# Dense products in token spans of 240 and 280, the high weights streaming both parts of the first span at once

### Which function is being tuned?

```python
def cross_attn(h, mk, mv, w_xq, xq_norm, w_xo):
    q = rmsnorm((h @ w_xq).reshape(b, t, X_HEADS, X_HEAD), xq_norm)
    ...
    return o @ w_xo

def swiglu(h, w_gu, w_down):
    gu = h @ w_gu
    return (jax.nn.silu(gu[..., :FF]) * gu[..., FF:]) @ w_down

def reference(...):
    for i in range(DEPTH):
        ...        # o = mixer(rmsnorm(x)): cols = h @ w_in, two head groups, concatenated @ w_out
        xp = xp + o
        mk, mv = memory_kv(mem_prompt, mem_norm[i], w_xkv[i], xk_norm[i])
        xp = xp + cross_attn(rmsnorm(xp, norm_cross[i]), mk, mv, w_xq[i], xq_norm[i], w_xo[i])
        xp = xp + swiglu(rmsnorm(xp, norm_ffn[i]), w_gu[i], w_down[i])
        ...        # the same for xs, the sample tokens
```

### Which lines change?

The second span grows to 280 tokens and the first shrinks to 240. High and low parts of the activations now lie in one tensor, low first. On the first span the high weights stream low and high together, one matmul of 480 columns into one bank, in two halves of 240; the low weights then stream the high part into the second half. On the second span there are three matmuls of 280 columns as before. A k-step is five matmuls instead of six, of 1560 columns in both. The two halves of the first span are added on VectorE: with a copy and an add before the scaling by the norm's factor, or with one more add into x. The memory product keeps its single span of 256.

```diff
--- before.py
+++ after.py
+CUT = 240
...
+class Parts:
+
+
+    def __init__(self, t, kt):
+        self.t, self.kt = t, kt
+
+    def __getitem__(self, part):
+        return self.t[:, 1 - part, 0:self.kt]
+
+    def both(self, k, a, b):
+
+        return self.t[:, :, k, a:b]
...
-        self.src = [self.place("src_hi", MAP["c"] + 12 * N, [KT, N], F32R), self.place("src_lo", at, [KT, N], F32R)]
-        self.hid = [self.place(f"hid_{p}", at + i * FT * N, [FT, N], F32R) for i, p in enumerate(("hi", "lo"))]
-        self.mx = [self.place(f"mx_{p}", at + 2 * FT * N + i * KT * N, [KT, N], F32R) for i, p in enumerate(("hi", "lo"))]
+        self.src = Parts(self.place("src", at, [2, 20, N], F32R), KT)
+        self.hid = Parts(self.place("hid", at, [2, FT, N], F32R), FT)
+        self.mx = Parts(self.place("mx", at + 2 * FT * N, [2, KT, N], F32R), KT)
         at = MAP["c"] + 24 * N
-        self.mem_x = [self.place(f"mem_{p}", at + i * KT * MEM, [KT, MEM], F32R) for i, p in enumerate(("hi", "lo"))]
+        self.mem_x = Parts(self.place("mem", at, [2, KT, MEM], F32R), KT)
...
-                passes = ((hi, leg.x[0]), (hi, leg.x[1]), (lo, leg.x[0]))
-                for n, (w, v) in enumerate(passes):
-                    first, last = u % per == 0 and k == 0 and n == 0, u % per == per - 1 and k == kt - 1 and n == 2
-                    for s, (a, b) in enumerate(leg.spans):
-                        if isinstance(i, int) and (u, k, s) in begun:
-                            continue
-                        ins = nc.tensor.matmul(self.ps[:, 2 * (o % 2) + s, 0:b - a], w[:, k, :], v[:, x, a:b],
-                                               start=first, stop=last)
+                first, last = u % per == 0 and k == 0, u % per == per - 1 and k == kt - 1
+                for s in range(len(leg.spans)):
+                    if isinstance(i, int) and (u, k, s) in begun:
+                        continue
+                    ins = self.passes(leg, 2 * (o % 2), s, x, hi[:, k], lo[:, k], first, last)
...
+    def passes(self, leg, bank, s, x, hi, lo, first, last):
+
+
+        nc, (a, b) = self.nc, leg.spans[s]
+        high, low = leg.x[0][:, x, a:b], leg.x[1][:, x, a:b]
+        if b - a == CUT:
+            two = self.ps[:, bank, 512 - 2 * CUT:512].rearrange("p (x n) -> p x n", x=2)
+            nc.tensor.matmul(two, hi, leg.x.both(x, a, b), start=first, stop=False)
+            return nc.tensor.matmul(two[:, 1], lo, high, start=False, stop=last)
+        out = self.ps[:, bank + s, 0:b - a]
+        nc.tensor.matmul(out, lo, high, start=first, stop=False)
+        nc.tensor.matmul(out, hi, high, start=False, stop=False)
+        return nc.tensor.matmul(out, hi, low, start=False, stop=last)
...
-            a, b = leg.spans[s]
-            for n, (w, v) in enumerate(((hi, leg.x[0]), (hi, leg.x[1]), (lo, leg.x[0]))):
-                nc.tensor.matmul(self.ps[:, 2 * (u % 2) + s, 0:b - a], w[:, k, :], v[:, k, a:b],
-                                 start=k == 0 and n == 0, stop=k == kt - 1 and n == 2)
+            self.passes(leg, 2 * (u % 2), s, k, hi[:, k], lo[:, k], k == 0, k == kt - 1)
...
+    def tile_out(self, bank):
+
+        return self.banks(bank, 2)[:, 512 - CUT:512 - CUT + N]
+
+    def tile_low(self, bank):
+        return self.ps[:, bank, 512 - 2 * CUT:512 - CUT]
...
-        self.nc.vector.tensor_tensor(out, self.pair(2 * (o % 2)), self.rstd[:].rearrange("p (s n) -> p s n", s=2),
-                                     ALU.mult).then_inc(self.product_read[o % 2].sem, 1)
+        bank = 2 * (o % 2)
+        first, low = self.tile_out(bank)[:, 0:CUT], out[:, 0:CUT]
+        self.dve.step(self.nc.vector.tensor_copy(low, self.tile_low(bank)))
+        self.dve.step(self.nc.vector.tensor_tensor(first, first, low, ALU.add))
+        self.nc.vector.tensor_tensor(out, self.tile_out(bank), self.rstd[:], ALU.mult).then_inc(self.product_read[o % 2].sem, 1)
...
     def added_tile(self, dve, leg, o):
 
 
         self.tile_done(dve, leg, o)
-        x = self.tile_pair(self.x, o)
-        self.nc.vector.tensor_tensor(x, x, self.pair(2 * (o % 2)), ALU.add).then_inc(self.product_read[o % 2].sem, 1)
+        x, bank = self.x[:, o], 2 * (o % 2)
+        self.dve.step(self.nc.vector.tensor_tensor(x[:, 0:CUT], x[:, 0:CUT], self.tile_low(bank), ALU.add))
+        self.nc.vector.tensor_tensor(x, x, self.tile_out(bank), ALU.add).then_inc(self.product_read[o % 2].sem, 1)
...
     SPANS = [(0, HALF), (HALF, N)]
+    DENSE = [(0, CUT), (CUT, N)]
...
-            leg = self.leg(self.lin["in0"], self.mx, self.SPANS)
+            leg = self.leg(self.lin["in0"], self.mx, self.DENSE)
```

More of the change, by code:

```diff
@@ L791, in projected @@
                 self.split(dve, leg.at + o + 2)
-            self.scaled_tile(dve, leg, norm, o, self.tile_pair(self.c, o if order is None else order[o]))
+            self.scaled_tile(dve, leg, norm, o, self.c[:, o if order is None else order[o]])
             if o in beside:
@@ L820, in out_memory_query @@
         with self.stage() as block:
-            legs = self.out_leg, self.leg(xkv, self.mem_x, [(0, MEM)]), self.leg(xq, self.mx, self.SPANS)
+            legs = self.out_leg, self.leg(xkv, self.mem_x, [(0, MEM)]), self.leg(xq, self.mx, self.DENSE)
             @block.sync
@@ L1021, in _ @@
                         self.split(dve, legs[2].at + o + 2)
-                    self.scaled_tile(dve, legs[2], norm, o, self.tile_pair(q, o))
+                    self.scaled_tile(dve, legs[2], norm, o, q[:, o])
                     if o == 2:
@@ L1049, in feed_forward @@
         with self.stage() as block:
-            legs = [self.xo_leg, self.leg(gu, self.mx, self.SPANS),
-                    self.leg(down, self.hid, self.SPANS, 2)]
+            legs = [self.xo_leg, self.leg(gu, self.mx, self.DENSE),
+                    self.leg(down, self.hid, self.DENSE, 2)]
             if not last:
@@ L1054, in feed_forward @@
                 next_gain, next_norm = self.param("g_mix"), Norm(self)
-                legs.append(self.leg(self.lin["in1"], self.mx, self.SPANS))
-            def stacked(t):
-                return t[:].rearrange("p (s n) -> p s n", s=2)
+                legs.append(self.leg(self.lin["in1"], self.mx, self.DENSE))
             @block.sync
@@ L1133, in _ @@
                     self.split(dve, g + 2)
-                    self.scaled_tile(dve, legs[1], norm, 2 * t, stacked(self.gate[t % 2]))
-                    self.scaled_tile(dve, legs[1], norm, 2 * t + 1, stacked(self.up))
+                    self.scaled_tile(dve, legs[1], norm, 2 * t, self.gate[t % 2])
+                    self.scaled_tile(dve, legs[1], norm, 2 * t + 1, self.up)
                     self.tile_read(dve, legs[1], 2 * t + 1)
@@ L2229, in rwkv_output @@
             his, done = self.take(self.source_hi, KT), self.take(self.source_ready, 4)
-            self.out_leg = self.leg(following, self.src, self.SPANS)
+            self.out_leg = self.leg(following, self.src, self.DENSE)
             @block.sync
@@ L2368, in attention @@
             his = self.take(self.source_hi, HP + 1)
-            self.xo_leg = self.leg(following, self.src, self.SPANS)
+            self.xo_leg = self.leg(following, self.src, self.DENSE)
             @block.sync
```

### Where does the old version spend its time?

One profiled execution on the slowest core, in us unless ns is written; L12 is line 12 of the kernel. 1 busy time (PEld: TensorE's weight loads), 2 busy tenths in 40 slices (PEclk: granted clock), 3 DMA queues, 4 the chain that ended last, 5 costly groups with the idle time before them and its releaser, 6 DMA issues. The chain is left out here.

```text
span 2099.7 us, 40063 instructions
## 1 busy us (share of the span) xinstructions
PE 1979.3 (94%) x17677; PEld 1851.2 (88%) x17677; DVE 1195.2 (57%) x1469; ACT 505.3 (24%) x845; POOL 236.9 (11%) x222
## 2 busy tenths in 40 slices
PE   7999889989899999999999988888898899999999
PEld 6999669879859999999999975577897599999999
DVE  6885574568446555554457447455864365555432
ACT  2222544242232111110022035343322221111000
POOL 3110122022102000000110011112311020000000
PEclk9999889999999999999999999899899999999999
DMA  5222220024362222232222233302345422222321
GB/s 195 81 79 84 81 94 4 2 93 163 133 257 98 93 85 96 90 107 93 81 75 93 86 113 95 125 15 72 146 170 196 194 84 99 89 91 90 111 97 55
DMA packets 55284, 215.44 MB, mean 103 GB/s; under 512 B 6771, under 2 KB 9459, under 8 KB 48627
## 3 DMA queue, kind: packets, MB, share of 16 engines
q1 hardware_dynamic: 55154, 213.59, 28.6%
HBM read 198.07 MB, written 15.50 MB: 102 GB/s over the span
## 5 line engine op out<-in xcount | busy, mean ns | idle before, releaser
L594 PE MATMUL ps<-mx_hi,w_hi 128*128 128x260 f32 x2560 | 521.8, 285 | 17.5 <-DVE w_lo L567 9.6
L594 PE MATMUL ps<-mx_hi,w_lo 128*128 128x260 f32 x2560 | 517.5, 284 | 0.0
L594 PE MATMUL ps<-mx_lo,w_hi 128*128 128x260 f32 x2560 | 516.6, 283 | 0.0
L594 PEld LDWEIGHTS ps<-mx_hi,w_hi 128*128 128x128 f32 x2560 | 397.1, 189 | 21.8 <-DVE w_lo L567 9.8
L594 PEld LDWEIGHTS ps<-mx_hi,w_lo 128*128 128x128 f32 x2560 | 396.5, 189 | 0.0
L594 PEld LDWEIGHTS ps<-mx_lo,w_hi 128*128 128x128 f32 x2560 | 395.6, 189 | 0.0
L565 DVE CAST w_hi<-w 128x1024 fp32r<-128x1024 f32 (+1 forms) x240 | 180.7, 753 | 287.4 <-PE ps L594 287.1
L567 DVE TENSOR_TENSOR w_lo<-w,w_hi 128x1024 fp32r<-128x1024 f32 (+1 forms) x240 | 315.2, 1313 | 8.3
L594 PE MATMUL ps<-hid_hi,w_hi 128*128 128x260 f32 x704 | 141.8, 283 | 0.0
L594 PE MATMUL ps<-hid_hi,w_lo 128*128 128x260 f32 x704 | 141.7, 283 | 0.0
L594 PE MATMUL ps<-hid_lo,w_hi 128*128 128x260 f32 x704 | 141.3, 282 | 0.0
(11 more groups left out here) (519 smaller groups left out, 2783.3 us busy)
## 6 DMA issues: line engine op xcount, KB each, us to landing
w<-in_w_gu SPq DMA_DIRECT2D x88, 512.0 KB, 3.2
w<-in_w_in SPq DMA_DIRECT2D x56, 512.0 KB, 3.2
w<-in_w_down SPq DMA_DIRECT2D x32, 704.0 KB, 4.0
w<-in_w_xkv SPq DMA_DIRECT2D x32, 512.0 KB, 3.3
scr<-in_mem_k SPq DMA_DIRECT2D x10, 1024.0 KB, 6.9
scr<-in_mem_v SPq DMA_DIRECT2D x10, 1024.0 KB, 14.9
w<-in_w_out SPq DMA_DIRECT2D x16, 512.0 KB, 7.0
w<-in_w_xq SPq DMA_DIRECT2D x16, 512.0 KB, 3.3
```

The costliest lines, as they stand in the source:

```text
L594: ins = nc.tensor.matmul(self.ps[:, 2 * (o % 2) + s, 0:b - a], w[:, k, :], v[:, x, a:b], start=first, stop=last)
```

### How long did it take before?

| | |
|---|---|
| time, median of 3 | 2098.3 us (2097.37 to 2103.6) |
| span of the profiled execution | 2099.7 us |
| PE busy | 1979.3 us, 94% of the span, 17677 matmuls |
| PEld busy | 1851.2 us, 88% |
| DVE busy | 1195.2 us, 57%, 1469 instructions |
| ACT busy | 505.3 us, 24% |
| POOL busy | 236.9 us, 11% |
| DVE w_hi (L565) waited for PE ps (L594) | 287.1 us, 128 times |
| DVE reading tiles (L692, L700) waited for PE | 141.6 + 136.0 + 31.8 us |

### What was expected?

The prediction took TensorE to set the pace in the dense products: 2098.3 us, less 21.5 for fewer matmuls, plus 4 for VectorE's exposed work, gives 2081 us, range 2066 to 2106.

### Faster or slower?

New time over old: 1.0055, so slower.

| | before | after |
|---|---|---|
| time, median | 2099.2 us (2097.4 to 2103.6) | 2114.6 us (2109.9 to 2115.4) |
| ratio to before | | 1.0055, 95% interval 1.0035 to 1.0075 |
| profiled execution: time, span | 2099.7 us span | 2109.9 us, 2108.1 us span |
| PE busy, matmuls | 1979.3 us, 17677 | 1971.3 us, 15789 |
| DVE busy, instructions | 1195.2 us, 1469 | 1352.7 us, 1837 |

The change made the kernel slower by 0.55%, about 11.5 us by the ratio (interval 7 to 16 us; the plain difference of the two medians, 15.4 us, lies within it). The profiled execution of the changed kernel was its fastest, so the trace shows less of the loss than the median. There are 1888 matmuls fewer and 157 us more of VectorE work. Where each lands is seen in two places.

A forecast was written before the change was run, and what follows sets the result against it.

The forecast's parts named there:

- the matmul's price: Dense products: 11.4 ns beyond streaming charged per matmul, not per column; one fewer in each of 1888 k-steps saves 21.5 us.
- The rows of 256 and 260 columns: Memory product (256, about 118 ns apart) and dense products (260, 119.8 ns): each read as about 11 ns over streaming.
- Plain f32: Profile row of 256 columns at two cycles each: pitch 216 ns, 2.6 ns over streaming, used to support a per-matmul price.
- VectorE beside the products: VectorE's added copy and adds at tile reads: hidden in gate and up units, about 4 us showing elsewhere.
- the gate and up units: VectorE waits 3.1 and 2.0 us per pair for TensorE there, so its added work hides.
- the crowded first 200 us: Early stretch where VectorE's added work shows; about 4 us together with the places where TensorE waits for the last tile.
- the stage ends: TensorE waits for the last tile (stage's end, norm, final tile); within the about 4 us shared with the first 200 us.
- a floor of 118 ns: Rival, 240-column matmuls: weight load floors them at 118 ns, 12.7 us come back, 2094 results; no separate chance given.
- two cycles per column: Rival, matmuls under 256 columns: 200 ns instead of 100, 189 us more, about 2270 us; slower overall had 0.18.

### Why was the prediction wrong?

**Outcome.** The kernel was forecast 18 us faster (2081 us, range 2066 to 2106) and became 11.5 us slower (2114.6 us median, ratio 1.0055). The main cause is VectorE's added work, a copy and an add of 240 columns for each scaled tile and one more add for each tile added into x: 17 us, measured both ways. Without it the changed kernel took 0.9972 of the time before; with it alone, on the old matmuls, the kernel before took 1.0081. The fewer matmuls gave back about 6 us. By the ratios the forecast was 29 us off: 15.6 of them are the matmul's price (21.5 against 5.9) and 13.4 VectorE's (4 against 17.4). The first shrank the gain to 6 us, the second turned it into a loss.

**The price of a matmul (mis-sized).** The forecast took a start-to-start time of 119.8 ns for 260 columns, subtracted 108.3 ns of streaming at 2.4 GHz, and charged all of the remaining 11.4 ns to the matmul, so that dropping one of six would save 21.5 us over 1888 k-steps. The measured k-step went from 720.9 to 716.7 ns: 4.1 ns in the units of 8 k-steps. In the down units, of 11 k-steps, the mean distances from start to start add up to 720.6 ns before and 718.3 after, 2.3 ns. Over 1536 and 352 k-steps that is an estimate of 7.2 us, and the kernel without VectorE's work gained 5.9. So most of the excess does not leave with the matmul. In the gate and up units of the changed kernel the mean distance from start to start is 217.5 ns for 480 columns and 110.2 for 240: 0.447 ns for each column more, not 0.417, and 2.9 ns left for the matmul. With the 480 columns split again into two matmuls the step took 723.3 ns, 7.6 ns for each added one. That one matmul more or less costs between 2 and 8 ns in this stream is shown; how the rest divides is not. The line through 240 and 480 columns gives 119.1 ns for 260 and 128.1 for 280, and the traces have 120.1 and 129.6, so no one price per column with one per matmul fits all four. (The 119.8 ns of the forecast came from counting matmuls in 100 us; the starts give 120.1.) The rows of 256 and 260 columns that the forecast leaned on differ by 4 columns in 260: nothing with so small a difference can tell a price per matmul from one per column. Plain f32, at 2.6 ns over its streaming, was taken to show that columns stream at their clock; that does not carry to the rounded type, whose 256 columns take 118 ns where those of plain f32 take 216.

The Trainium skill, page "TensorE: Matmul & The Clock Gate", section "Back-to-back issue gap", gives N / 2.4 + 2.5 ns at full clock for what it calls the isolated gap of a matmul; by it one matmul less per step is 2.5 ns, 4.7 us over 1888 steps as an estimate. The measured 4.1 and 2.3 ns per k-step are near it. The distances themselves are not: it would give 102.5 ns for 240 columns and 202.5 for 480, where the trace has 110.2 and 217.5. For a stream of weight loads and matmuls the same section gives about 131 ns at 512 columns, and 480 columns took 217.5 ns in the stream here. The measurements decide.

**VectorE beside the products (the step that failed, and the one that turned the sign).** The forecast checked the gate and up units, found 3.1 and 2.0 us of waiting per pair, and held. It was right there: VectorE still waits 1.03 us there, ahead of the cast that splits the weights. For "the crowded first 200 us" and the stage ends together it wrote 4 us with no row behind it; VectorE's work cost 17. In the first layer's input projection VectorE had only 2.04 us of idle time in each pair of units of 13.7 us, and the work added 1.76. That alone would still fit. But one cast of the weights there runs beside a 2.40 us multiply on GpSimd, and it ended 0.55 to 0.56 us after that multiply whether it had started 1.93, 1.49 or 0.29 us into it. With VectorE's idle time used up it starts earlier against GpSimd's work, and takes 2.67 us where it took 1.02. 1.76 and 1.65 exceed 2.04, and the pair takes 15.0 us. With GpSimd's multiply cut to 8 of 512 columns the changed kernel came down by 7 us, from 1.0055 to 1.0021, its pair to 13.6 us, while the same cut did nothing to the kernel before (1.0005). So the held cast is worth about 7 of the 17 us. With the change taken back in this projection alone, 27 of 208 tiles, the kernel took 0.9986: 14.5 us of the loss are gone, with room for 9 to 20.

The Trainium skill says why such a pair collides: the page "VectorE: DVE Perf Modes", section "Mode 2×_2P — use both read ports for one tensor", has single-source copies from SBUF use both read ports, and "GPSIMD Engine Reference", section "Specifications", has GpSimd share SBUF interfaces with VectorE, in contention with VectorE instructions that use both ports or have two SBUF inputs. The cast (one f32 source, 1024 elements in 0.69 us) and its end behind GpSimd's agree. So does the subtraction of two SBUF tensors that took 3.31 us instead of 1.22 beside such a multiply, and the reads of PSUM that kept their length beside one.

**The rivals named.** Both were prices of a matmul below 256 columns. 240 columns take 110.2 ns from start to start, so neither a floor of 118 ns nor two cycles per column exists here. The rival that came true, VectorE turning into the limit of one stage, was not among them, and 0.18 for slower was too little.

**Left over.** Undone in the first projection, the kernel is 2.9 us faster than before, with no VectorE work at all 5.9 us: the remaining tile reads cost about 3 us, which is the size forecast for stage ends. The intervals of these two overlap, so this is likely rather than shown. In the trace of the change 2.7 of the 10.1 us lost in the first projection fall before the cast for its fifth unit, where the granted clock was 0.83 from 20 to 30 us and 1.00 before the change; whether this comes with the change or by chance is open. So the 17 us are shown to be VectorE's as a whole, the held cast to be about 7 of them, and the division of the rest is not settled. Why the rounded type takes 0.45 to 0.46 ns per column, and not the 0.417 of 2.4 GHz, was not tried.

### What carries over to other kernels?

Before moving work to an engine with a low mean busy share, take its idle time per repetition in the fullest stage, not the kernel's mean: here 57% overall hid a loop with 2 us to spare in 13.7. Look also at what the other engines run beside it, since an instruction that loses its slack may slide fully under one that blocks it. A fixed price per instruction can't be read from sizes that hardly differ. Here even the line through 240 and 480 columns missed 260 and 280 by 1.0 and 1.5 ns; taking one instruction out of the stream is the direct measurement.

### What did the runs show of the hardware?

- A cast from f32 in SBUF to the rounded type (128x1024, 0.69 us alone) that overlaps a GpSimd multiply of two SBUF tensors is held until that has ended: 1.02 us when it came late in it, 2.67 us when it came 0.29 us after its start, ending 0.55 to 0.56 us behind GpSimd in both. With that multiply cut to 0.23 us, over before the cast starts, it is 0.69 us.
- A subtraction of two SBUF tensors (128x1024, 1.22 us alone) that started 0.32 us after such a multiply took 3.31 us. A copy, an add and a multiply with an operand in PSUM took their usual 0.40, 0.42 and 0.70 us beside one.
- Rounded matmuls with 240, 260, 280 and 480 columns have mean distances of 110.2, 120.1, 129.6 and 217.5 ns from start to start at a granted clock of 1.00; there is no step between 260 and 240 columns. Splitting the 480 columns into two matmuls added 7.6 ns to a k-step, 3.6 on the two themselves and 4 on those behind them.
